# The short convolution in two channel halves beside the later groups of its input projection

### Which function is being tuned?

```python
def short_conv_mixer(h, w_in, w_conv, w_out):
    gate_b, gate_c, u = jnp.split(h @ w_in, 3, axis=-1)
    z = lax.conv_general_dilated(
        gate_c * u, w_conv[:, None, :], window_strides=(1,),
        padding=[(CONV_WIDTH - 1, 0)], dimension_numbers=("NWC", "WIO", "NWC"),
        feature_group_count=D_MODEL)
    return (gate_b * z) @ w_out
...
        f = swiglu(rms_norm(x, g[0]), w_ffn_gate[layer, 0], w_ffn_up[layer, 0], w_ffn_down[layer, 0])
        x = x + 0.5 * rms_norm(f, g[1])
        h = rms_norm(x, g[2])
        if layer < N_A_LAYERS:
            m = short_conv_mixer(h, w_conv_in[layer], w_conv[layer], w_conv_out[layer])
...
        x = x + rms_norm(m, g[3])
        f = swiglu(rms_norm(x, g[4]), w_ffn_gate[layer, 1], w_ffn_up[layer, 1], w_ffn_down[layer, 1])
```

### Which lines change?

The columns of the input projection are taken in the order C, U, B of the first channel half, then C, U, B of the second. C*U of a half is formed after groups 1 and 4. Two transposed channel tiles lie together in a bank, and so the shifts of the taps read PSUM; the tap without a shift is done by ScalarE with a scale. The transposes of C*U stand between the two entries of groups 2 and 5, those of B's first half between the entries of group 3, and those of B's second half within the first part of the output projection. The first half of the result goes to `hth` and `htl`, the second to `xh` and `xl`. The output projection takes the first half's k tiles first, beginning with column half 1. `later=` calls the convolution's steps after each group's evacuation and weight splits; the range (6, 7) has two of the output projection's entries split after group 4.

```diff
+CONV_COLS = (1024, 2048, 0, 1536, 2560, 512)
...
-        for c in range(0, n, 512):
+        for c in starts or range(0, n, 512):
...
-    linear("conv_in", a["w_conv_in"][0])
+    linear("conv_in", a["w_conv_in"][0], starts=CONV_COLS)
...
-        cpad = flat[:, 0:516].rearrange("p (b n) -> p b n", b=2)
-        zaccs = [flat[:, 516:772], flat[:, 1284:1540]]
-        zb = flat[:, 772:1284].rearrange("p (b n) -> p b n", b=2)
-        cu_ready, cu_copied, conv_split = sem("cu_ready"), sem("cu_copied"), sem("conv_split")
+        zconv = [[flat[:, 1024 * h + 512 * b:1024 * h + 512 * b + 512] for b in range(2)] for h in range(2)]
+        cu_ready, tap_ready, conv_hi, conv_split = sem("cu_ready"), sem("tap_ready"), sem("conv_hi"), sem("conv_split")
...
-            def group(which):
+            def group(which, between=None):
...
                 x_half(dst, e0, 0, 0, False, read=read)
+                if between:
+                    between()
                 x_half(dst, e1, 1, 4, True, done=done)
...
-                cu = P3(D, D, 0, 3 * D)
-                bg = P3(0, D, 0, 3 * D)
-                for k in range(KT):
-                    if k % 4 == 0:
-                        pe.wait_ge(cu_ready, k // 4 + 1)
-                    ks = slice(k * P, (k + 1) * P)
-                    bank_transposes(k % 2, [(t * P, cu[:, t, ks]) for t in range(TT)] +
-                                    [(S + t * P, bg[:, t, ks]) for t in range(TT)])
-                pe.wait_ge(conv_split, KT)
+                cu, bg = P3(D, D, 0, 3 * D), P3(0, D, 0, 3 * D)
+                def cu_transposes(half):
+                    pe.wait_ge(cu_ready, half + 1)
+                    fill(cu, 2 * half)
+                    fill(cu, 2 * half + 1)
+                def b_transposes(half, used_by, count):
+                    for t in range(TT):
+                        pe.wait_ge(used_by[t], count)
+                    fill(bg, 2 * half)
+                    fill(bg, 2 * half + 1)
+                head()
+                group("d")
+                group("gu", lambda: cu_transposes(0))
+                group("d", lambda: b_transposes(0, gu_used, n.gu))
+                group("gu")
+                group("d", lambda: cu_transposes(1))
+                es = [ent[n.next:n.next + 2], ent[n.next + 2:n.next + 4]]
+                n.next += 4
+                def part(t, half, nn, ks=range(4)):
+                    e = es[half][nn]
+                    pe.wait_ge(lo_done[e.slot], e.raw_before + 1)
+                    mm = x_rows(DD[:, 2 * t + nn, :], e, half, t, ks, (hth, htl) if half == 0 else None)
+                    if t:
+                        mm.then_inc(used[e.slot], 1)
+                    return mm
+                pe.wait_ge(conv_split, 2)
+                part(0, 0, 1, range(2))
+                b_transposes(1, d_used, n.d)
+                n.d += 1
+                part(0, 0, 1, range(2, 4))
+                part(0, 0, 0)
+                part(1, 0, 0)
+                pe.wait_ge(conv_split, 4)
+                part(0, 1, 0)
+                part(0, 1, 1).then_inc(d_ready, 1)
+                part(1, 0, 1)
+                part(1, 1, 0)
+                n.x += 1
+                x_bank(0, 0)
+                x_bank(0, 1)
+                part(1, 1, 1)
...
-            head()
-            for g in range(1, 6):
-                group("gu" if g % 2 == 0 else "d")
             pe_conv()
-            full_to_dd()
...
-            def act_conv():
-                for k in range(KT + 1):
-                    if k < KT:
-                        n.t[k % 2] += 1
-                        act.wait_ge(t_ready[k % 2], n.t[k % 2])
-                        nc.scalar.activation(cpad[:, k % 2, 2:2 + S], TB[:, k % 2, 0:S], ACT.Copy).then_inc(cu_copied, 1)
-                    if k:
-                        j = k - 1
-                        act.wait_ge(t_used[j % 2], n.t[j % 2])
-                        nc.scalar.activation(xh[:, j, :], zb[:, j % 2, :], ACT.Copy).then_inc(xh_done, 1)
+            def act_taps(half):
+                for b in range(2):
+                    n.t[b] += 1
+                    act.wait_ge(t_ready[b], n.t[b])
+                    for j in range(2):
+                        k = 4 * half + 2 * b + j
+                        ins = nc.scalar.activation(zconv[half][b][:, j * S:(j + 1) * S], TB[:, b, j * S:(j + 1) * S], ACT.Copy,
+                                                   scale=col2[:, 16 + k:16 + k + 1])
+                    ins.then_inc(tap_ready, 1)
+            def act_conv_hi(half):
+                for b in range(2):
+                    n.t[b] += 1
+                    act.wait_ge(t_used[b], n.t[b])
+                    hi = hth[:, 2 * b:2 * b + 2, :] if half == 0 else xh[:, 4 + 2 * b:6 + 2 * b, :]
+                    nc.scalar.activation(hi.rearrange("p k n -> p (k n)"), zconv[half][b], ACT.Copy).then_inc(conv_hi, 1)
+            def act_conv(g):
+                if g in (1, 4):
+                    act_taps(g // 4)
+                if g == 2:
+                    act_conv_hi(0)
...
-            evacuate("pre1", "conv_in", (6, 6), lambda g, t: P3(512 * g, 512, 0, 3072)[:, t, :])
-            act_conv()
+            evacuate("pre1", "conv_in", (6, 7), lambda g, t: P3(CONV_COLS[g], 512, 0, 3072)[:, t, :], later=act_conv)
+            split_to(seg["conv_out"] + 3)
+            act_conv_hi(1)
...
-                if g >= 4:
-                    i = g - 4
-                    p3 = P3(0, 3 * D, 0, 3 * D)
+                if g in (1, 4):
+                    half, p3 = g // 4, P3(0, 3 * D, 0, 3 * D)
                     for t in range(TT):
-                        if i == 0:
+                        if half == 0:
+                            dve.wait_ge(d_used[t], n.d)
+                        else:
                             dve.wait_ge(gu_used[t], n.gu)
-                        else:
-                            dve.wait_ge(d_used[t], n.d)
-                    cs = slice(D + 512 * i, D + 512 * i + 512)
-                    us = slice(2 * D + 512 * i, 2 * D + 512 * i + 512)
+                    cs = slice(D + 512 * half, D + 512 * half + 512)
+                    us = slice(2 * D + 512 * half, 2 * D + 512 * half + 512)
                     nc.vector.tensor_tensor(p3[:, :, cs], p3[:, :, cs], p3[:, :, us], ALU.mult).then_inc(cu_ready, 1)
-            def dve_conv():
-                def lo(k):
-                    n.xh += 1
-                    dve.wait_ge(xh_done, n.xh)
-                    nc.vector.tensor_tensor(xl[:, k, :], zb[:, k % 2, :], xh[:, k, :].bitcast(F32), ALU.subtract)\
-                        .then_inc(conv_split, 1)
-
-                chain(nc.vector.memset(cpad[:, :, 0:2], 0.0))
-                for k in range(KT):
-                    b = k % 2
-                    zacc = zaccs[b]
+            def dve_taps(half):
+                for b in range(2):
                     n.t[b] += 1
-
-                    def w(j):
-                        return col2[:, 8 * j + k:8 * j + k + 1]
-
-                    dve.wait_ge(cu_copied, k + 1)
-                    chain(nc.vector.tensor_scalar(zacc, cpad[:, b, 2:2 + S], w(2), None, ALU.mult))
-                    chain(nc.vector.scalar_tensor_tensor(out=zacc, in0=cpad[:, b, 1:1 + S], scalar=w(1), in1=zacc,
-                                                         op0=ALU.mult, op1=ALU.add))
-                    chain(nc.vector.scalar_tensor_tensor(out=zacc, in0=cpad[:, b, 0:S], scalar=w(0), in1=zacc,
-                                                         op0=ALU.mult, op1=ALU.add))
-                    nc.vector.tensor_tensor(zb[:, b, :], zacc, TB[:, b, S:2 * S], ALU.mult).then_inc(t_used[b], 1)
-                    if k:
-                        lo(k - 1)
-                lo(KT - 1)
+                    dve.wait_ge(tap_ready, 2 * half + b + 1)
+                    for tap in (1, 0):
+                        for j in range(2):
+                            k, shift = 4 * half + 2 * b + j, 2 - tap
+                            z = zconv[half][b][:, j * S + shift:(j + 1) * S]
+                            ins = nc.vector.scalar_tensor_tensor(out=z, in0=TB[:, b, j * S:(j + 1) * S - shift],
+                                                                 scalar=col2[:, 8 * tap + k:8 * tap + k + 1], in1=z,
+                                                                 op0=ALU.mult, op1=ALU.add)
+                        if tap:
+                            chain(ins)
+                    ins.then_inc(t_used[b], 1)
+            def dve_conv_split(half):
+                for b in range(2):
+                    n.t[b] += 1
+                    dve.wait_ge(t_ready[b], n.t[b])
+                    dve.wait_ge(t_used[b], n.t[b] - 1)
+                    z = zconv[half][b]
+                    nc.vector.tensor_tensor(z, z, TB[:, b, :], ALU.mult).then_inc(t_used[b], 1)
+                for b in range(2):
+                    dve.wait_ge(conv_hi, 2 * half + b + 1)
```

(28 more changed lines are left out.)

### What did one profiled run look like?

How to read it: one execution, slowest core, us unless ns; L and a number is a source line. 1 busy time by engine, 2 the same in 40 slices (tenths; PEclk the granted TensorE clock), 3 DMA queues, 4 the chain that set the end, 5 groups by cost and what they waited for, 6 DMA issues and landing times.

```text
span 1527.4 us, 17343 instructions
## 1 busy us (share of the span) xinstructions
PE 1410.1 (92%) x6508; PEld 1150.4 (75%) x6508; DVE 837.1 (55%) x956; ACT 683.8 (45%) x868; POOL 49.5 (3%) x95
## 2 busy tenths in 40 slices
PE   5999999589999999999966899999999968999997
PEld 4888878478888787888854678887787647778886
DVE  4455565664555655545658554556667165655553
ACT  4344454343444544443455444345663164354442
POOL 1000010010000100000010000000000000000000
PEclk9999999799999999999997999999999977999999
DMA  7555646155556455555530255565643311455550
GB/s 257 166 191 187 213 157 227 35 163 176 190 180 233 146 185 165 184 184 192 210 138 1 83 184 186 191 209 166 221 165 123 128 56 56 165 188 172 191 179 28
DMA packets 160157, 247.10 MB, mean 162 GB/s; under 512 B 9006, under 2 KB 104424, under 8 KB 160104
## 3 DMA queue, kind: packets, MB, share of 16 engines
q1 hardware_dynamic: 159824, 246.28, 48.5%
q10 hardware_dynamic: 280, 0.10, 0.0%
HBM read 245.30 MB, written 1.05 MB: 161 GB/s over the span
## 4 chain that ended last, share of the span: by engine, by line
PE 83%; DVE 8%; ACT 5%; issue 2%; POOL 1%; DMA 0%; ACTq 0%; POOLq 0%; DVEq 0%
PE GU L484 15%; PE GU L486 15%; PE GU L485 15%; PE DD L484 10%; PE DD L486 10%; PE DD L485 10%; DVE wlo L1453 2%; ACT whi L1052 2%; PE TB L520 2%; PE TB L654 2%; ACT xh L1064 1%; DVE xl L1468 1%; PE DD L895 1%; DVE sm L1691 1%; ACT junk L1072 1%
## 5 line engine op out<-in xcount | busy, mean ns | idle before, releaser
L1453 DVE TENSOR_TENSOR wlo<-raw,whi 128x2048 fp32r<-128x2048 f32 (+1 forms) x226 | 512.9, 2282 | 273.1 <-ACT whi L1052 273.1
L1052 ACT ACTIVATE whi<-raw 128x2048 fp32r<-128x2048 f32 (+1 forms) x226 | 429.1, 1909 | 172.5 <-PE DD L486 169.9
L484 PE MATMUL GU<-whi,xh 128*128 128x512 f32 (+1 forms) x1088 | 435.4, 400 | 23.5 <-DVE hid L1566 11.5
L485 PE MATMUL GU<-wlo,xh 128*128 128x512 f32 (+1 forms) x1088 | 427.2, 393 | 0.0
L486 PE MATMUL GU<-whi,xl 128*128 128x512 f32 (+1 forms) x1088 | 427.2, 393 | 0.0
L484 PEld LDWEIGHTS GU<-whi,xh 128*128 128x128 f32 x1088 | 207.5, 191 | 71.9 <-issue 17.6
L486 PEld LDWEIGHTS GU<-whi,xl 128*128 128x128 f32 x1088 | 207.3, 191 | 44.2
L485 PEld LDWEIGHTS GU<-wlo,xh 128*128 128x128 f32 x1088 | 207.6, 191 | 40.4
L484 PE MATMUL DD<-whi,hth 128*128 128x512 f32 x480 | 188.4, 393 | 0.0
L486 PE MATMUL DD<-whi,htl 128*128 128x512 f32 x480 | 186.9, 389 | 0.0
L485 PE MATMUL DD<-wlo,hth 128*128 128x512 f32 x480 | 186.8, 389 | 0.0
(11 more groups left out here) (253 smaller groups left out, 963.2 us busy)
## 6 DMA issues: line engine op xcount, KB each, us to landing
raw<-in_w_ffn_gate SPq DMA_DIRECT2D x88, 512.0 KB, 4.0
raw<-in_w_ffn_up SPq DMA_DIRECT2D x88, 512.0 KB, 4.9
raw<-in_w_ffn_down SPq DMA_DIRECT2D x88, 512.0 KB, 4.3
raw<-in_w_ff SPq DMA_DIRECT2D x64, 512.0 KB, 4.3
raw<-in_w_in SPq DMA_DIRECT2D x40, 512.0 KB, 4.6
raw<-in_w_conv_in SPq DMA_DIRECT2D x24, 512.0 KB, 4.9
raw<-in_w_kv SPq DMA_DIRECT2D x16, 512.0 KB, 4.8
raw<-in_w_conv_out SPq DMA_DIRECT2D x8, 512.0 KB, 4.7
```

The source lines that it names most:

```text
L484: pe.matmul(dst, h, w_h, start=start, stop=False)
L485: pe.matmul(dst, h, w_l, start=False, stop=False)
L1052: nc.scalar.activation(whi[s][:, 0:size], raw[s][:, 0:size], ACT.Copy).then_inc(hi_done[s], 1)
L1453: nc.vector.tensor_tensor(wlo[s][:, 0:size], raw[s][:, 0:size], whi[s][:, 0:size].bitcast(F32), ALU.subtract).then_inc(lo_done[s], 1)
```

### How long did it take before?

| what | value |
|---|---|
| median of three runs | 1531.5 us |
| profiled execution | 1529.18 us |
| its span | 1527.4 us |
| TensorE matmul busy | 1410.1 us (92%) |
| VectorE busy | 837.1 us (55%) |
| ScalarE busy | 683.8 us (45%) |
| mean granted TensorE clock | 0.962 of full speed |
| chain of waits that ended last | PE 83%, DVE 8%, ACT 5%, issue 2% |
| busy tenths of PE, slices 7 to 9 of 40 | 9, 5, 8 |
| granted clock in tenths, slices 7 to 9 | 9, 7, 9 |
| DMA, slices 7 to 9 | 227, 35, 163 GB/s |

### Did it help?

Change in run time: -1.3%.

The changed kernel takes 1511.33 us (median of four runs, 1509.53 to 1512.55); beside it the kernel before took 1531.44 us (1531.21 to 1532.52). The ratio is 0.9866, its 95% interval 0.9849 to 0.9883: 20.1 us, or 1.3%, faster.

What follows compares the result with a forecast made beforehand. TensorE was taken to set the time until the input projection's sixth group ends, then the short convolution alone; the 24.9 us hole less 4.5 us of transposes saves 20.4 us, forecast 1511.3 us, range 1508.5 to 1515.

Steps and rivals of the forecast that it cites:

- The hole: Between input projection's group 5 and output projection: TensorE only transposes or waits, 23.2 us, plus 1.7 us low clock, 24.9 us.
- The transposes: All 32 transposes of the convolution's inputs stay on TensorE and cost 4.1 to 4.5 us.
- its 20.4 us: Predicted saving, all on the path: the hole's 24.9 us less 4.5 us for transposes.
- VectorE has room: Half's taps, evacuation and splits fit a 10.7 us group; second half's 8.3 us runs under output projection without a wait.
- The feared way to a slower kernel: VectorE holds back later groups, clock near 0.67 through five groups: adds 27 us, ends at 1538 us; chance of slower 0.03.
- The next network starts from the same state: After the output projection: the next network starts unchanged, so the whole 20.4 us goes from the path.

Runs made afterwards that it cites:

- the new form alone: Changed kernel with new column order and cheaper convolution, but all convolution after group 5, none under the output projection, weights split behind it: 1530.11 us against 1532.96 us.

### Why was the prediction right?

**The hole.** The prediction took the stretch in which TensorE only waits or transposes, 23.2 us between the input projection's last group and the output projection, plus 1.7 us of matmuls at the low clock behind it, and said that it would close but for the 32 transposes. So it did: in the changed kernel the output projection starts 0.23 us after the start of the last matmul of the input projection, as closely as any two matmuls follow each other, and TensorE is busy without a gap, at full clock, from 236 to 298 us. This is the main cause of the 20.1 us: from the end of the feed-forward network before to the output projection's first finished row tile the kernel took 115.83 us before and takes 94.63 us now, 21.2 us less.

**Its parts.** The change's name puts the gain into the place beside the projection's later groups. The runs show that, with the rest of the change in place, this place is a third of it. With transposes and taps of both halves back behind the last group, and all else as changed, the stretch was still 14.35 us shorter than before (1518.45 us in all). With only the cheaper form of the convolution it was 2.0 us shorter (1530.11 us), and with only the weight splits moved ahead in the old kernel 2.7 us (1529.08 us). Between the new form alone and the changed kernel with nothing beside the projection lie 12.4 us, and two things were put in at once there: the output projection starts on the first half while the second is made, and the weights are split by then. Its start after group 5 went from 20.8 to 7.9 us. What each gives by itself is not shown, as no run has the new form with early weights and without the start on the first half. An estimate from the trace of the new form alone: its convolution ended 15.0 us after group 5, so early weights would give up to 5.8 of these 12.9 us, twice what they gave in the old kernel, and the start on the first half the other 7.1. The last 7 us of the stretch come from the place beside the groups. The overlap with the output projection is needed too (its price is no further part of the sum): a changed kernel whose output projection waited for the second half lost 5.2 us of the stretch. The prediction didn't part these; its sum was over the hole as a whole.

**The transposes.** Priced at 4.1 to 4.5 us for four lots of eight, from the 1.03 us that a lot took on the timeline. A lot costs 0.93 us (group 5 with one takes 11.81 us, a group without one 10.88), so 3.7 us. The sum with it, 24.9 - 3.7 = 21.2 us, is what the stretch shows; the term was too large by up to 0.8 us. Three smaller slips of the prediction change nothing: it took 10.7 us for a group's 48 matmuls, from VectorE's start on one group to TensorE's end of the next, where like set against like gives 10.88 us; 1531.5 less its 20.4 us is 1511.1 and not 1511.3 us; and 53.4 us of work at a clock of 0.67 would add 26.3 us and not 27.

**VectorE has room.** The prediction said that taps, evacuation, product and weight splits fit into a group, and that the second half's product and split are done under three parts of the output projection. Both held: VectorE idled 1.6 us before the next group's end in both groups with taps, and the second half was ready 4.4 us early. The weights that it is multiplied with were closer, 2.2 us early. From the product to the last of the two weight splits VectorE took 7.1 us (284.12 to 291.21 us), where 8.3 us were predicted. A kernel that did all eight taps of the first half twice had a stretch of 94.49 us, no longer than without. The feared way to a slower kernel, with VectorE holding back the groups and the clock at 0.67 through five of them, needed a group that waits for VectorE; there is none.

**The next network starts from the same state.** So the prediction had it. From the end of the stretch to the end of the attention's output projection the same operations stand 21.4 to 21.7 us earlier in the changed kernel's trace (0.5 us of it lay ahead of the stretch). Then the two profiled executions differ: the fourth feed-forward network took 182.0 us before at a granted clock of 1.00 and 184.6 us after at 0.98, with the same 808 matmuls (the windows of before and after; times, busy PE, PEld, DVE, ACT, POOL, clock, DMA share, GB/s):

```profile
869.90:1051.90 182.00, 177.95 (x808) 146.75 (x807) 94.68 (x77) 81.61 (x79) 4.39 (x7) 1.00 0.57 186
848.50:1033.10 184.60, 180.50 (x808) 148.65 (x807) 94.70 (x77) 81.62 (x79) 4.40 (x7) 0.98 0.56 183
```

The changed convolution isn't needed for it: the old kernel with only its weight splits moved took 184.7 us there, at 0.98 as well, and so did the other profiled kernels (184.5 to 184.8 us). The profiled execution of the kernel before is the odd one. This is most of why the profiled spans differ by 17.8 us while the stretch gained 21.2; the medians of the timed runs, 20.1 us apart, lie between. That the predicted 1511.3 us met the measured 1511.33 us so closely is luck in part: runs of the changed kernel lie 3 us apart, and the 0.8 us by which the transposes were overpriced is of the size of what the launch kept less than the stretch (20.1 against 21.2 us).

### What carries over to other kernels?

When TensorE stands still for a chain on other engines, first split the chain in two along the axis that the next product sums over, and have that product's weights ready: it can then start on the first half. Here this, with cheaper operations, closed two thirds of the hole before anything ran beside the earlier product, while each of the lesser edits alone gave only 2 to 3 us, since the next wait in line took the rest. Count in the clock with every wait that is added or removed: in the kernel whose output projection waited for the second half, 3.2 us of idle time cost 5 us.

### What did the runs show of the hardware?

The low clock is a bill that comes after the wait. In the old kernel the first eight matmuls behind the hole came 0.43 us apart and then 0.23; with the weights split early and the hole 3.75 us shorter, thirteen came at the slow pace: the full pace was back 26.7 us after group 5 before and 25.2 us after it with early weights, 1.5 us sooner for a start 3.75 us sooner, and 1 us of the gain was lost. The bill can come late: in the kernel whose output projection waited for the second half, behind waits of 0.89 and 2.33 us with eight transposes between them, the first six matmuls (from 286.79 us) still came 0.23 to 0.33 us apart, and only then eight at the slow pace (288.31 to 291.69 us). The Trainium skill, "TensorE: Matmul & The Clock Gate", section "Wait — 56ns, not 53.3ns?", puts a matmul of 512 columns at 426.7 ns apart at the lower and 215.7 ns at the full clock; the trace agrees on the first (0.43 us) and shows 0.227 us on the second (48 matmuls in 10.88 us), which decides here.

Wider operations of VectorE save a fixed part each: the product of 256 columns took 0.34 us from its start to the next one's (283.61 to 283.95 us in the old kernel), two of 512 columns together 1.29 us by the row, of which one alone takes 0.69 us, so 0.60 us apart: 0.60 us for 512 columns where two operations of 256 take 0.68. The Trainium skill, "Vector Engine (DVE) Microarchitecture Reference", section "5.2 Measured stream behaviour on trn2", gives 1.0417 ns for a column and about 75 ns for an operation; an estimate from it is 0.34 and 0.61 us, and the trace agrees.

One kernel's executions differ, and with them the granted clock. The kernel with the doubled taps had spans of 1501.1, 1509.8, 1511.0 and 1513.5 us at mean granted clocks of 0.975, 0.963, 0.965 and 0.961. Why the clock differs between them isn't shown by these runs. For a difference of 3 us the stretch in the trace is the better measure than the time of the launch.
